# A mixture-of-experts kernel: the first expert in chunks of 32 rows, and a new order of two sets of weight loads

**Trace summary.** One profiled execution on the slowest core, in us unless ns is written; L12 is line 12 of the kernel. 1 busy time (PEld: TensorE's weight loads), 2 busy tenths in 40 slices (PEclk: granted clock), 3 DMA queues, 4 the chain that ended last, 5 costly groups with the idle time before them and its releaser, 6 DMA issues.

```text
span 1148.0 us, 16633 instructions
## 1 busy us (share of the span) xinstructions
PE 983.4 (86%) x6353; PEld 367.9 (32%) x6354; DVE 399.7 (35%) x680; ACT 188.2 (16%) x310; POOL 9.4 (1%) x14
## 2 busy tenths in 40 slices
PE   5999999999797969697878789998878888878886
PEld 2877547432232212121222223222222222222221
DVE  0776584524322222222222222223222222222225
ACT  2685114301101000001010100100000000000002
POOL 0001000000000000000000000000000000000000
PEclk9999999999999999999999999999999998999898
DMA  9997497899999999999999998999999999999994
GB/s 377 387 333 292 174 359 275 325 387 428 429 426 430 427 432 427 432 427 432 427 432 428 431 429 353 407 429 429 429 429 429 429 429 429 429 429 429 429 429 208
DMA packets 44177, 456.12 MB, mean 397 GB/s; under 512 B 4662, under 2 KB 5658, under 8 KB 15962
## 3 DMA queue, kind: packets, MB, share of 16 engines
q1 hardware_dynamic: 42240, 453.13, 94.4%
q10 hardware_dynamic: 1914, 2.67, 0.7%
HBM read 454.73 MB, written 1.05 MB: 397 GB/s over the span
## 4 chain that ended last, share of the span: by engine, by line
DMA 52%; PE 38%; DVE 4%; ACT 3%; issue 2%; ACTq 0%; SPq 0%; DVEq 0%
DMA pairs<-in_w_gu 48%; PE ps L831 16%; PE ps L812 6%; PE ps L860 4%; DMA hv<-in_w_dn 3%; PE ps L666 2%; PE ps L556 1%; PE ps L558 1%; PE ps L557 1%; PE ps L638 1%; DMA ring<-in_ada_w 1%; DVE area L1544 1%; PE ps L453 1%; ACT w_hi L1019 1%; PE ps L653 1%
## 5 line engine op out<-in xcount | busy, mean ns | idle before, releaser
L831 PE MATMUL ps<-pairs,area 128*32 128x512 f32 x3200 | 402.4, 640 | 102.2 <-DMA pairs<-in_w_gu 102.1
L1564 DVE TENSOR_TENSOR merged<-merged,ps 128x2048 f32<-128x2048 f32 x33 | 75.5, 2288 | 567.7 <-PE ps L812 567.7
L831 PEld LDWEIGHTS ps<-pairs,area 128*32 128x32 f32 x3200 | 97.2, 111 | 395.9 <-issue 305.4
L860 PE MATMUL ps<-pairs,areas 128*64 128x512 f32 (+1 forms) x544 | 117.0, 595 | 4.8 <-ACT areas L1160 4.8
L1156 ACT ACTIVATE area<-area 128x512 f32<-128x512 f32 x33 | 20.8, 630 | 580.5 <-DVE area L1538 580.5
L812 PE MATMUL ps<-ye,areas 64*128 64x512 f32 x272 | 79.2, 707 | 0.7 <-ACT ye L1164 0.7
L771 PE MATMUL ps<-x_sb,area 128*64 128x512 f32 x272 | 65.9, 605 | 1.1 <-DVE area L1513 0.3
L860 PEld LDWEIGHTS ps<-pairs,areas 128*64 128x64 f32 (+1 forms) x544 | 37.4, 135 | 72.6 <-issue 71.8
L1276 DVE TENSOR_TENSOR w_lo<-ring,w_hi 128x1024 fp32r<-128x1024 f32 x36 | 44.6, 1252 | 31.6 <-ACT w_hi L1019 31.5
L1164 ACT ACTIVATE ye<-ps 128x512 f32<-128x512 f32 x33 | 19.7, 598 | 193.0 <-PE ps L860 193.0
L1019 ACT ACTIVATE w_hi<-ring 128x1024 fp32r<-128x1024 f32 x36 | 37.4, 1056 | 71.3 <-DMA ring<-in_w_out 32.3
(11 more groups left out here) (244 smaller groups left out, 772.5 us busy)
## 6 DMA issues: line engine op xcount, KB each, us to landing
pairs<-in_w_gu SPq DMA_DIRECT2D x124, 2048.0 KB, 23.9
pairs<-in_w_dn SPq DMA_DIRECT2D x32, 2048.0 KB, 30.3
areas<-in_w_dn SPq DMA_DIRECT2D x16, 2048.0 KB, 28.0
hv<-in_w_dn SPq DMA_DIRECT2D x16, 2048.0 KB, 32.3
ring<-in_ada_w SPq DMA_DIRECT2D x24, 1024.0 KB, 8.3
ring<-in_w_in SPq DMA_DIRECT2D x14, 1024.0 KB, 10.7
pairs<-in_w_gu SPq DMA_DIRECT2D x8, 1024.0 KB, 8.4
ring<-in_w_out SPq DMA_DIRECT2D x4, 1024.0 KB, 8.4
```

Of the source, the lines that this page charges most:

```text
L831: last = mm(hidden(q, c), xg[:, kk % 4, rows_at:rows_at + PART], both(unit, q), start=False, stop=(kk == GU_UNITS - 1), skip_group_check=True)
L860: last = mm(ps[at:at + PART * parts, DOWN, :], lhs, unit[:, ws], start=(u == 0 and (r == 0 or parts == 1)), stop=(u == DN_UNITS - 1 and (r ...
L1564: V.tensor_tensor(yacc[:, :, :], yacc[:, :, :], ps[:, TURN:8, :].rearrange("p (t h) n -> p t (h n)", t=TT), ALU.add)\
```

**Timings so far.**

| what | value |
|---|---|
| median of 3 runs | 1150.84 us |
| the profiled execution: its own time / its span | 1149.74 us / 1148.0 us |
| PE busy | 983.4 us (86%) |
| mean DMA rate over the span | 397 GB/s |
| GB/s in slices 5 to 11 of 40 (28.7 us each; 115 to 316 us) | 174, 359, 275, 325, 387, 428, 429 |
| rate in most slices from 290 us on | 427 to 432 GB/s |
| chain that ended last | DMA 52%, PE 38%, DVE 4%, ACT 3% |
| of it gate/up weights on their way | 48% |

**Task.**

```python
def moe(h, router_w, router_b, w_gu, b_gu, w_dn, b_dn):
    ...
    logits = (xt @ router_w + router_b).astype(jnp.float32)
    top_v, top_i = lax.top_k(logits, TOP_K)          # 4 of 32, 256 rows
    gates = jax.nn.softmax(top_v, axis=-1)
    ...
    def expert_block(args):
        xb, e = args
        gu = xb @ w_gu[e] + b_gu[e]                  # 1024 -> 2048
        gate, up = jnp.split(gu, 2, axis=-1)
        gate = jnp.minimum(gate, SWIGLU_LIMIT)
        up = jnp.clip(up, -SWIGLU_LIMIT, SWIGLU_LIMIT)
        act = (up + 1.0) * gate * jax.nn.sigmoid(SWIGLU_ALPHA * gate)
        return act @ w_dn[e] + b_dn[e]               # 1024 -> 1024
    ...
    y = jax.ops.segment_sum(yr.astype(jnp.float32) * row_gate[:, None], row_tok, num_segments=T)
```

**Patch.** Place 0 now runs in chunks of up to 32 rows with one part (its slot table row, its count of chunks, its kind in the constants, and its call on TensorE), as the small places do. The loads for places 2 and 3 are now issued by the common loop: gate/up first, then down.

```diff
@@ queue of weights
-            for n in range(ROUND, 2 * ROUND):
-                e = expert_at(n)
-                down_after(n, e, n % ROUND)
-                gate_up_after(n, e)
             def rounds(a, b):
 
                 with sp.Fori(a, b) as rnd:
                     for r in range(ROUND):
                         e = expert_at(rnd * ROUND + r)
                         gate_up_after(rnd * ROUND + r, e)
                         down_after(rnd * ROUND + r, e, r)
 
-            rounds(2, LARGEST // ROUND)
+            rounds(1, LARGEST // ROUND)
@@ TensorE
-            n_of_first = pe.value_load(n_first[0:1, 0:1], min_val=1, max_val=CHUNKS)
+            n_of_first = pe.value_load(n_first[0:1, 0:1], min_val=1, max_val=CHUNKS_SMALL)
...
             with pe.Fori(0, n_of_first) as c:
-                chunk(c, 0, 0, 0, PARTS_IN)
+                chunk(c, 0, 0, 0, 1)
@@ VectorE
-            picks(0, 0, CHUNKS_SMALL)
+            picks(0, 0, 0)
...
-            V.tensor_copy(n_first[:, :], per_e[0:1, 0:1]).then_inc(s["first_ready"], 1)
+            V.tensor_copy(n_first[:, :], by_count[0:1, 1:2]).then_inc(s["first_ready"], 1)
...
-            V.scalar_tensor_tensor(out=chunk_c[:, :], in0=k("chunk")[0:1, :], scalar=float(CHUNKS_SMALL),
-                                   in1=ps[0:1, 4, 256:256 + LIST], op0=ALU.add, op1=ALU.subtract)\
+            V.scalar_tensor_tensor(out=chunk_c[:, :], in0=k("chunk")[0:1, :], scalar=1.0,
+                                   in1=ps[0:1, 4, 256:256 + LIST], op0=ALU.mult, op1=ALU.subtract)\
                 .then_inc(s["chunks_ready"], 1)
-            gated_picks(1, 0, CHUNKS_SMALL)
+            gated_picks(1, 0, 0)
@@ constants
+    is_small[0] = 1
```

**After the run.** Change in run time: -0.36%.

The changed kernel takes 1147.31 us (median of 8 runs, 1144.78 to 1148.80), the kernel before 1150.80 us (median of 8 runs, 1149.92 to 1152.27) in the same comparison. The ratio, estimated from all these runs together, is 0.9964, 95% interval 0.9954 to 0.9975: 4.1 us less, between 2.9 and 5.3. (The quotient of the two medians alone is 0.9970, 3.5 us.) The profiled execution's span is 1143.2 us against 1148.0 us.

The account below looks back on a forecast made before the run. Weight transfers were taken to set the pace from place 1 on, at about 429 GB/s. Closing their idle time around place 0, two deficits summing to 4.3 us, gave a likeliest time of 1146.5 us, range 1144.0 to 1164.5.

Parts of the forecast that it names:

- PE time saved there is not itself a gain: Around place 0: TensorE's saved time counts only where it cuts the weight transfers' idle time, 4.3 us in all.
- The place's new times: Place 0: gate/up 8.0 us shorter, down shorter by half of 7.09 us, place 1 beginning near 234 instead of 245.6 us.
- the landing of place 1's weights: Place 1's last gate/up unit lands at 219 + 19.6 us, just as place 2's gate/up may be asked for, about 238.
- The sum's first term: Weight transfers from 220 to 230 us: 349 GB/s instead of 429, as place 0 frees gate/up units slowly; 1.9 us recoverable.
- the second term: Weight transfers from 240 to 250 us: 324 GB/s instead of 429, queue standing at place 2's down weights; 2.4 us recoverable.
- The order of loads: Place 2's loads: gate/up asked for from about 238 us, down then waits for nothing in front; transfers run without a gap.
- The risk: Place 0: expert 0 has more than 32 rows, takes two chunks of 16.8 us, about 1163.5 us; slower given 0.30.

**Why the prediction was right.**

The prediction was that the weight transfers set the pace from place 1 on, that they stood idle twice around place 0 for 4.3 us in sum, that a one-part place 0 would close both gaps, and that nothing else would come of it: 1146.5 us from 1150.84. Measured were 1147.31 us, and 4.1 us (2.9 to 5.3) by the ratio.

**The main cause.** The gain is idle time of the weight transfers around place 0 that the shorter place 0 fills; TensorE's saved work is not itself a gain. In the trace the rate rose from 349 to 388 GB/s between 220 and 230 us and from 324 to 415 between 240 and 250, and over 220 to 280 us the time missing from 429 GB/s fell from 4.7 to 1.7 us. With the chunks of 32 alone and the order of loads as before, the kernel took 1145.52 us, ratio 0.9965 (0.9954 to 0.9976): all of the gain. With 7.1 us of useless products added on TensorE behind that short place 0, under the same old order, so that place 1 began 6.5 us later, but still in time for the queue, it took 1144.50 us, ratio 0.9966 (0.9953 to 0.9978): the gain stayed whole.

**"PE time saved there is not itself a gain" held.** TensorE's busy time fell by 11.3 us and the kernel's time by some 4. With 11.4 us of useless products between the short place 0 and place 1 the kernel took 1149.55 us under the old order of loads and 1157.28 us under the new one, with the same TensorE work; the difference was what the queue had to send meanwhile (433 against 46 GB/s from 240 to 250 us).

**The place's new times held, the landing of place 1's weights did not.** Foreseen were 8.0 us less for gate/up, half of 7.09 us for down, and a start of place 1 near 234 us. Gate/up's busy time fell by 7.8 us, down takes 3.64 us, place 1 starts at 234.8, and gate/up of place 2 is asked for at 238.8 us (238 was foreseen). The prediction had place 1's last unit land just then, at 219 + 19.6 us; it landed at 242.8, which only left the request more time. Down is halved as one part puts four products on four strips of the array side by side where two parts fill only two halves: 32 records in 3.64 us instead of 7.09. The Trainium skill, TensorE: Matmul & The Clock Gate, Part 3: Packing small matmuls, says that an array addressed in tiles of 32 by 32 can run several matmuls at once; this trace agrees.

**The sum's first term was too large.** The prediction let the transfers run without a gap from then on, and so booked all that was missing from 429 GB/s between 220 and 230 us, 1.9 us, as recoverable. The changed kernel still loses 1.0 us there (388 GB/s): the first 2.5 us run at 262 GB/s in the kernel before and at 265 in the changed one, because the first unit is asked for only at 219.3 (219.2) us, which the change does not touch. What the change could take back there was (388 - 349) x 10 / 429 = 0.9 us. This stretch also varies from execution to execution: 363 to 396 GB/s in the five kernels with the short place 0, 326 and 349 in the two with the long one. Of the second term, 2.4 us (between 240 and 250 us), 2.1 came back. So the trace accounts for 3.0 us around place 0, and for 3.2 in the kernel with the short place 0 and the old order. The ratio's 4.1 us has its lower bound at 2.9, so 3.0 is within it, and that the forecast 4.3 came so near to 4.1 is in part luck. The two profiled executions differ by 4.8 us: they are 3.1 us apart at 650 us, and nearly all of the rest arose by 809 us, around a later stop of the queue (157.1 us from one request to another before, 155.5 after). The kernel with the same long place 0 and only the order of loads changed took 155.2 us there, so that rest isn't owed to the long place 0.

**The order of loads was taken as harmless, and with the short place 0 it is.** It adds nothing that the intervals could show (ratio 0.9964 with it, 0.9965 without). What the prediction left unsaid is that it uses up slack that the old order keeps: alone, with place 0 at 64 rows, it made the kernel slower by 7.4 us, 1156.72 us, ratio 1.0064 (1.0048 to 1.0079). The transfers then ran at 88 GB/s from 240 to 250 us. Down ahead of gate/up lets down of place 2 fill the queue while place 1 has not yet used its first weights.

**The risk did not come true.** The prediction gave 0.68 to an expert 0 with at most 32 rows, and so 0.32 to a larger one with two chunks and 1163.5 us (0.30 to a slower kernel). The changed kernel still runs 33 chunks, and its gate/up matmul records fell from 3200 to 3136, one part fewer, so expert 0 has at most 32 rows in this input. The rows before the change couldn't tell, so that part of the forecast was a chance taken and not a thing known. What a larger expert 0 would cost was not run.

**What to carry to other kernels.**

Where transfers run at their full rate nearly everywhere, price a change by the gaps in the rate, in windows of a few microseconds, and split each gap into what the change can fill and what is there before the first request goes out. Work saved on the compute engine counts only if it releases a buffer that the queue is standing at. In an in-order queue of loads, ask first for the buffer that comes free first: an order that costs nothing while the compute engine is ahead can become a loss once that engine is late (here about 11 us late, a loss of 7.4 us to the kernel before). And compare two single executions at several points, not only at their ends: here 3.1 of 4.8 us were there at 650 us, and the rest came later.

**What the hardware showed that was not expected.**

The chain of waits and the time disagree. The 7.06 us of useless products stood on the chain that ended last, yet did not lengthen the kernel (ratio 0.9966 with them, 0.9965 without): the weight load on which TensorE waited next landed no later, at 301.1 us against 302.0 us without them. An engine's share of the chain can thus be far more than what shortening it would bring.

A delay of 11.4 us on TensorE behind the short place 0 cost the old order of loads not once but twice: 1.8 us at place 2's gate/up and 1.5 us at place 3's down, some 20 us later. The queue holds back everything behind the load whose buffer isn't free. With the new order and the same products hardly any weights flowed for lack of one buffer (46 GB/s from 240 to 250 us), though place 2's down buffers had been free since about 236 us, when place 0's down ended. The Trainium skill, DMA: Bandwidth & Descriptors, Anatomy of one DMA, says that "DMA engines do not wait on semaphores", as the wait is made by the issuing sequencer ahead of the transfer; the trace agrees, since the requests themselves went out late (place 2's gate/up at 251.7 us).
